# An S5 scan moved between mLSTM's steps in a two-layer hybrid decoder on eight cores

**Profile.** The page is one execution under the profiler, slowest core; times in us unless marked ns, Lnnn a source line. Parts: engine busy times, 40 slices in busy tenths (PEclk is TensorE's granted clock), DMA queues, the critical chain, the costliest instruction groups (busy, mean ns, idle before and its releaser), DMA issues.

```text
span 1323.8 us, 18897 instructions; the slowest of 8 cores (1311.0 to 1323.8 us)
## 1 busy us (share of the span) xinstructions
PE 892.2 (67%) x6700; PEld 431.1 (33%) x6700; DVE 764.2 (58%) x1409; ACT 493.5 (37%) x730; POOL 95.5 (7%) x90
## 2 busy tenths in 40 slices
...
DMA  9924343100026546271393350400003736441223
GB/s 174 242 67 109 71 106 50 17 1 1 0 25 51 89 89 203 99 172 64 127 186 123 107 113 32 65 3 1 1 2 33 66 79 119 158 155 68 89 102 129
DMA packets 85690, 112.21 MB, mean 85 GB/s; under 512 B 10016, under 2 KB 55264, under 8 KB 84576
## 3 DMA queue, kind: packets, MB, share of 16 engines
...
## 4 chain that ended last, share of the span: by engine, by line
PE 44%; DVE 27%; issue 11%; ACT 9%; DMA 6%; SPq 2%; DVEq 1%; ACTq 0%; POOLq 0%
PE ps L672 18%; PE ps L1023 7%; DVE s_F L1485 7%; PE ps L678 4%; DVE s_xb L1485 3%; DMA s_xb<-xT 2%; PE ps L690 2%; DVE s_hnT L1493 2%; DVE s_F L1853 2%; ACT L1182 2%; PE ps L697 2%; SPq L2239 2%; DVE s_F L1893 1%; ACT s_F L1182 1%; PE ps L887 1%
## 5 line engine op out<-in xcount | busy, mean ns | idle before, releaser
L672 PE MATMUL ps<-s_hnT,s_wch 128*128 128x512 bf16 x1536 | 408.7, 424 | 16.8 <-ACT s_F L1182 4.3
L672 PEld LDWEIGHTS ps<-s_hnT,s_wch 128*128 128x128 bf16 x1536 | 157.5, 107 | 233.3 <-issue 108.3
L1182 ACT ACT_TABLE_LOAD x88 | 112.9, 1283 | 199.4 <-PE ps L1107 70.0
L1023 PE MATMUL ps<-s_mix,s_wch 128*128 128x512 bf16 x512 | 130.5, 420 | 16.2 <-DVE s_mix L1485 12.1
L1182 ACT ACTIVATE s_F<-ps 128x512 f32<-128x512 f32 (+3 forms) x104 | 63.1, 659 | 106.5 <-PE ps L977 56.2
L1485 DVE TENSOR_TENSOR s_F<-ps,s_F 128x512 f32<-128x512 f32 (+1 forms) x96 | 59.1, 661 | 67.9 <-PE ps L672 52.4
L678 PE MATMUL ps<-s_wch,s_hnT 128*128 128x260 bf16 (+1 forms) x512 | 76.4, 309 | 28.5 <-DVE s_wch L1485 16.2
L1023 PEld LDWEIGHTS ps<-s_mix,s_wch 128*128 128x128 bf16 x512 | 53.7, 106 | 89.3 <-issue 42.1
L678 PEld LDWEIGHTS ps<-s_wch,s_hnT 128*128 128x128 bf16 x512 | 53.3, 109 | 44.4 <-issue 30.4
L1853 DVE TENSOR_TENSOR s_F<-s_mix,s_F 128x1024 f32<-128x1024 f32 x32 | 39.0, 1219 | 24.0 <-ACT s_F L1182 13.6
L1485 DVE TENSOR_TENSOR s_F<-s_F 128x256 f32<-128x256 f32 (+3 forms) x70 | 41.5, 623 | 19.5 <-ACT s_F L1304 17.4
...
## 6 DMA issues: line engine op xcount, KB each, us to landing
s_wch<-w_in POOLq DMA_DIRECT2D x12, 1024.0 KB, 15.4
s_F<-c_rope SPq DMA_DIRECT2D x8, 1024.0 KB, 7.1
...
s_hnT<-xT SPq DMA_DIRECT2D x2, 2048.0 KB, 14.0
...
```

What stands on the lines that cost most here:

```text
L672: ins = e.matmul(ps[:, :], lhsT=wb[:, kt, c0:c0 + 128], rhs=hnT[:, kt, ts(b)], start=(kt == 0), stop=(kt == 7))
L1023: ins = e.matmul(ps[:, :], lhsT=wo[:, kt, cc(dt_ % 4)], rhs=mix[:, kt, ts(b)], start=(kt == 0), stop=(kt == 7))
L1182: e.activation(out=out, in_=in_, func=func, **kw).then_inc(*R.emptied(key))
```

**Old kernel.**

| | us |
|---|---|
| median of 3 runs | 1325.74 |
| lowest, highest | 1323.16, 1344.05 |
| the profiled execution | 1325.3 |
| its span (slowest core, 4) | 1323.8 |
| spans of the eight cores | 1311.0 to 1323.8 |

**Reference program.**

```python
hn = _rms_norm(x, norm_w)
proj = jnp.einsum('btd,de->bte', hn, w_in)
ro, ret_new = _retention(rq, rk, heads(r_v, RET_HEADS), ret_s)
mh, c_new, n_new, m_new = _mlstm(...)
sy, s5r_new, s5i_new = _s5(s_u, s5_re, s5_im, a_re, a_im, log_dt, b_re, b_im, c_re, c_im, d)
sy = jax.nn.gelu(sy)
sy = sy * jax.nn.sigmoid(jnp.einsum('btc,ce->bte', sy, s5_w_glu))
s5_out = sy * jax.nn.silu(s_g)
mix = jnp.concatenate([ret_out, ml_out, s5_out, xa_out], axis=-1)
y = x + jnp.einsum('bte,ed->btd', mix, w_out)
```

**Modification.**

- `WSLOTS`: y1 moves to the slot of B, G to the slot of A and D. W5 becomes one work set, x5b two state buffers, both in the slot of B; T1 and T2 move to rows 2 and 3 of mix, and Bpad, sBB and the rest into row 5.
- `RS` now holds S5's coefficients too, cut into finer steps: s5d (ScalarE's Exp), s5c(0), s5t (ScalarE's Exp and Sin), s5c(1) to s5c(8).
- `S5` is the new side list of the mLSTM units: s5k, s5_samp, and the scan in steps s5v(p) (v and first turn), s5x(p) (scans, second turn) and s5y(k) (y of two p's).
- `weave` holds side steps back from x_inter to the next x_sqr or x_xo, and yields at the end what is left.
- In `ML_P` the projection mq(0) comes ahead of mi.
- ms(0) goes to the start of the last mLSTM unit, ms(1) behind x_mean; s5_gate(0) to (3) stand alone behind the last unit.
- GpSimd computes eight tables of 256 elements each (`table(l, p)`), with p from 4 on behind x5(p - 4); G is loaded behind them; A is loaded ahead of B. SyncE fetches u2 right after the samples' retention.

```diff
-WSLOTS = ((("A", 1), ("D", 1), ("Y", 0)), (("mem", 2), ("E", 1), ("O0", 1)), (("memT", 1), ("C", 1), ("O1", 1)), (("B", 1), ("G", 1)), (("F", 1),))
+WSLOTS = ((("A", 1), ("D", 1), ("G", 1)), (("mem", 2), ("E", 1), ("O0", 1)), (("memT", 1), ("C", 1), ("O1", 1)), (("B", 1), ("Y", 0)), (("F", 1),))
...
-ML_P = [("mf",), ("mi",), ("mq", 0), ("mq", 1), ("mk", 0), ("mk", 1), ("mv", 0), ("mv", 1), ("mo", 0), ("mo", 1), ("gate", 0), ("gate", 1)]
+ML_P = [("mf",), ("mq", 0), ("mi",), ("mq", 1), ("mk", 0), ("mk", 1), ("mv", 0), ("mv", 1), ("mo", 0), ("mo", 1), ("gate", 0), ("gate", 1)]
...
-S5_PREP = [("s5c", 0), ("s5c", 1), ("s5c", 2), ("s5c", 3), ("s5k",)]
-RS = [("rs", 0), ("rs", 1), ("memkv",)] + [("rs", i) for i in range(2, 8)]
+RS = [("s5d",), ("rs", 0), ("rs", 1), ("s5c", 0), ("memkv",), ("rs", 2), ("s5t",), ("rs", 3), ("s5c", 1), ("rs", 4), ("s5c", 2), ("rs", 5),
+      ("s5c", 3), ("s5c", 4), ("rs", 6), ("rs", 7)] + [("s5c", i) for i in range(5, 9)]
+S5 = [("s5k",), ("s5_samp",), ("s5v", 0), ("s5x", 0), ("s5v", 1), ("s5x", 1), ("s5v", 2), ("s5y", 0), ("s5x", 2), ("s5v", 3), ("s5x", 3), ("s5v", 4), ("s5y", 1),
+      ("s5x", 4), ("s5v", 5), ("s5x", 5), ("s5v", 6), ("s5y", 2), ("s5x", 6), ("s5v", 7), ("s5x", 7), ("s5y", 3)]
 XS = [("xs", 0), ("ms", 2), ("xk", 0), ("xk", 1), ("ms", 3), ("xk", 2), ("xk", 3), ("ms", 4), ("xk", 4), ("xk", 5), ("ms", 5), ("xk", 6), ("xk", 7), ("ms", 6),
       ("xm", 0), ("xm", 1), ("ms", 7), ("xm", 2), ("xm", 3), ("ms", 8), ("xm", 4), ("xm", 5)] + [("xv", c) for c in range(8)] + [("xe",)]
 
 
 def weave(main, side):
 
-    n, m, j = len(main), len(side), 0
+    n, m, j, held = len(main), len(side), 0, False
     for i, st in enumerate(main):
         yield st
-        while j < m and j * n < (i + 1) * m:
+        held = st[0] == "x_inter" or held and st[0] not in ("x_sqr", "x_xo")
+        while j < m and not held and j * n < (i + 1) * m:
             yield side[j]
             j += 1
+    yield from side[j:]
...
-        yield from weave(sum(units[NBLK:2 * NBLK], []), of(S5_PREP))
-        for st, side in zip(units[-1], of([("ms", 0), ("ms", 1)])):
-            yield from st
-            yield side
-        for k in range(4):
-            yield "s5_pair", l, k
-            yield "s5_gate", l, k
-        yield "s5_samp", l
+        units[-2][1:1] = of([("ms", 0)])
+        yield from weave(sum(units[NBLK:2 * NBLK], []), of(S5))
+        yield from units[-1][0]
+        yield "ms", l, 1
+        yield from units[-1][1]
+        for b in range(NBLK):
+            yield "s5_gate", l, b
...
-    W5 = [[F[8], F[9], F[10]], [F[11], s5ob[:, 0:512], s5ob[:, 512:1024]]]
+    w5f = wch[3][:].rearrange("p a b -> p (a b)").bitcast(F32)
+    W5 = [w5f[:, 512 * j:512 * j + 512] for j in range(3)]
+    x5b = [w5f[:, 1536 + 256 * j:1792 + 256 * j].bitcast(BF16).rearrange("p (r j) -> p r j", r=2) for j in range(2)]
...
-                e.wait_ge(*mixed(l, 1, NBLK - 2))
+                e.wait_ge(*R.empty(("num", l, 1, NBLK - 2, 1)))
...
+        def s5v(l, p):
+            a_, b_, c_ = W5
+            cos = AP(Tb.tensor, Tb[:, p % 4, 0, :].offset, [list(Tb.ap[0]), [0, 2], [1, 256]])
+            sin = Tb[:, p % 4, 1, :]
+            if p == 0:
+                e.wait_ge(*R.full(("gt", l, 0, NBLK - 1, 1)))
+            if p == 1:
+                e.wait_ge(*S.o_ysd.at(l))
+            if p < 2:
+                e.memset(x5b[p][:, :, 0:1], 0.0).then_inc(*V.up())
+            e.wait_ge(*S.tab.at(l, p))
+            key = ("sv", l, p)
+            e.wait_ge(*R.full(key))
+            e.wait_ge(*V.now())
+            tt(h2(a_), h2(bk(key)[:, :]), cos, ALU.mult).then_inc(*V.up())
+            tt(b_[:, LO], bk(key)[:, HI], sin, ALU.mult).then_inc(*V.up())
+            tt(b_[:, HI], bk(key)[:, LO], sin, ALU.mult).then_inc(*R.emptied(key))
+            e.wait_ge(*R.empty(key))
+            tt(a_[:, LO], a_[:, LO], b_[:, LO], ALU.add).then_inc(*V.up())
+            tt(a_[:, HI], a_[:, HI], b_[:, HI], ALU.subtract).then_inc(*V.up())
+
+        def s5x(l, p):
+            a_, b_, c_ = W5
+            cos = AP(Tb.tensor, Tb[:, p % 4, 0, :].offset, [list(Tb.ap[0]), [0, 2], [1, 256]])
+            sin = Tb[:, p % 4, 1, :]
+            rb = rho[:, p:p + 1].to_broadcast([128, 256])
+            e.wait_ge(*V.now())
+            for hf in (LO, HI):
+                e.tensor_tensor_scan(out=c_[:, hf], data0=rb, data1=a_[:, hf], initial=0.0, op0=ALU.mult, op1=ALU.add).then_inc(*V.up())
+            e.wait_ge(*V.now())
+            tt(h2(a_), h2(c_), cos, ALU.mult).then_inc(*V.up())
+            tt(b_[:, LO], c_[:, HI], sin, ALU.mult).then_inc(*V.up())
+            tt(b_[:, HI], c_[:, LO], sin, ALU.mult).then_inc(*V.up())
+            e.wait_ge(*V.now())
+            if p >= 2:
+                e.wait_ge(*R.full(("sy", l, p // 2 - 1, 1)))
+            for ri, op_ in ((0, ALU.subtract), (1, ALU.add)):
+                o = 256 * ri
+                tt(x5b[p % 2][:, ri, 1:256], a_[:, o:o + 255], b_[:, o:o + 255], op_).then_inc(*(V.up() if ri == 0 else S.x5.up(l, p)))
+            for ri, op_ in ((0, ALU.subtract), (1, ALU.add)):
+                o = 256 * ri + 255
+                tt(s5o[:, ri, p:p + 1], a_[:, o:o + 1], b_[:, o:o + 1], op_).then_inc(*(S.s5o.up(l) if (p, ri) == (7, 1) else V.up()))
+            if p == 7:
...
+        def table(l, p):
+            a16 = [AP(rs2, r * 256 + p * 32 + 16, [[TB, 128], [1, 16], [0, 16]]) for r in range(2)]
+            b16 = [AP(rs2, r * 256 + p * 32, [[TB, 128], [0, 16], [1, 16]]) for r in range(2)]
+            tmp = (T1, T2)[p % 2][:, 768:1024].rearrange("p (a b) -> p a b", a=16)
...
             wload("C", l, W[:, 768:1280])
-            e.wait_ge(*R.full(("rsc", l)))
+            e.wait_ge(*S.opart.at(l, 0))
+            e.memset(Yp.rearrange("p g r x -> p (g r) x")[:, :, 0:112], 0.0).then_inc(*S.yz.up(l))
             e.wait_ge(*R.full(("gt", l, 0, NBLK - 1, 1)))
             wload("D", l, W[:, 1280:1792])
-            wload("G", l, W[:, 2304:2816])
-            e.wait_ge(*S.opart.at(l, 0))
-            e.memset(Yp.rearrange("p g r x -> p (g r) x")[:, :, 0:112], 0.0).then_inc(*S.yz.up(l))
             e.wait_ge(*S.e5.at(l, 1))
             e.wait_ge(*R.full(("kk", l, 1, 1)))
-            tables(l, 0)
+            for p in range(8):
+                if p >= 4:
+                    e.wait_ge(*S.x5.at(l, p - 4))
+                table(l, p)
+            e.wait_ge(*R.full(("msc", l)))
+            wload("G", l, W[:, 2304:2816])
             e.wait_ge(*R.full(("msh", l)))
-            e.wait_ge(*R.empty(("mk_", l, NBLK - 1, 1)))
             wload("O0", l, d_wout[l][:, 0:512])
             wload("O1", l, d_wout[l][:, 512:1024])
-            tables(l, 1)
-            e.wait_ge(*S.x5.at(l, 3))
+            e.wait_ge(*S.x5.at(l, 7))
...
+            e.wait_ge(*S.o_u[0].at(l))
+            e.wait_ge(*S.o_st.at(l, 0))
+            e.wait_ge(*S.opart.at(l, 0))
+            for s_ in range(8):
+                e.dma_start(out=u2[16 * s_:16 * s_ + 16], in_=ud[l][s_].rearrange("(g c) j -> c g j", c=16)).then_inc(*S.ld_u.up(l, s_))
```

258 lines of the change are left out of this document (95 added, 163 removed).

**Predicted.** No engine was taken to bound the whole (TensorE 67% busy, VectorE 58%). Per layer -53.8 + 22 + 9 + 1.5 = -21.3; twice, and 3.6 once, is -46 from 1325.3: 1279 us, range 1243 to 1320.

**Outcome.** New time over old: 0.9609, so faster.

The changed kernel took 1271.74 us (median of four runs, 1269.65 to 1277.62) beside 1323.16 to 1325.74 of the kernel before: ratio 0.9609, 95% interval 0.9548 to 0.9671, faster. The forecast was 1279.0, in a range of 1243 to 1320: 46 us less, where it became 54. The profiled execution took 1269.83 us, and its slowest core is core 1. Slow executions, mostly ones in which the cores of one die had a lower granted clock, are left out (1344.05 and 1373.5 us of the kernel before, 1277.8 of e1, 1286.0 of e6), and of e10's single one (1301.46 us, a clock of 0.81 on cores 4 to 7) only cores 0 to 3 are compared.

The account below looks back on a forecast made before the run.

Parts of the forecast that it names:

- Ahead of attention: From the last mLSTM products to attention's first projection: 80.35 us become 26.6, 53.8 less per layer.
- mLSTM units: The four mLSTM units take in the scan and lose the coefficients: 163.3 us against 141.3, 22 more per layer.
- The waits for banks that Gelu holds: In mLSTM units, s5y and s5_samp hold two of three shared banks, so x_sc comes some 3 us later.
- The collision: VectorE operations wait for GpSimd's table operations while mLSTM blocks one and two run: 5 us per layer.
- Retention: Coefficient work fits mostly into VectorE's waits in retention, but stalls and table loads add 9 us per layer.
- the samples' steps: In retention, side steps ahead of state products or scores stall TensorE: two stalls at 3.5 us each per layer.
- Queues: Later GpSimd loads delay attention's first product by 1.5 us per layer; an earlier SyncE load saves 3.6 once.
- the 3.6: Layer 1's VectorE wait for the sample state's load vanishes as SyncE loads it early: 3.6 us saved once.
- A: Rival: the scan hides almost fully in the mLSTM units, -42 us per layer, 1237 us; chance 0.17.
- B: Rival: scan moved, not hidden, VectorE bounding the units; mLSTM 34, retention 17, 1318 us; chance 0.19.
- C: Rival: TensorE starves in mLSTM units and stays at its lower clock, 60 us per layer at most; chance 0.06.
- D: Rival: attention waits for weights G, queued behind the last table, 10 us per layer, 1299 us; chance 0.06.

Follow-up runs that it names:

- e1: Changed kernel with GpSimd issuing the first two cache loads ahead of the output weights: 1259.13 to 1267.31 us, ratio 0.9548.
- e6: Changed kernel with s5t and rs(2) exchanged, so s5t stands ahead of the second retention block's transposes: 1258.1 us in the profiled execution.
- e10: Changed kernel with mi back ahead of the first mq: 1278.7 us against 1258.4 on cores 0 to 3, one execution.
- e2: Changed kernel with Copy in place of Gelu in the four s5y steps, which alters the output: 1267.22 us in one execution.
- e7: Changed kernel with GpSimd issuing two of each table's six operations (wrong angles): first two mLSTM units lost 5.0 of 94.4 us, in layer 1 6.5 of 92.0.
- e8: Changed kernel with B loaded ahead of A in the first layer, as before the change: 1264.72 us in one execution.
- e3: Changed kernel with the S5 scan moved back behind the last mLSTM unit, ahead of the gate projections: 1332.65 us, ratio 1.0078.
- e4: Changed kernel with each layer's first four tables computed at once, in operations of 1024 elements, not 256: 1271.85 us in one execution.

**Why the prediction was right, and where its terms were off.**

**Ahead of attention, predicted 80.35 to 26.6.** It was 28.41, of four parts: x_mean 2.74 (420.24 to 422.98), ms(1) 7.94, x_var 1.6, then 64 gate matmuls in 16.1 (432.5 to 448.65), where I had 2.75, 5.9, 0.9 and 17. ms(1) was the miss. Here are the windows of ms(1) and of the gates in the changed kernel, and ms(1) in the one before:

```profile
422.90:430.90 8.00, 8.00 (x66) 7.88 (x66) 0.88 (x2) 1.23 (x2) 0.00 (x0) 0.50 0.84 259
432.50:448.60 16.10, 14.57 (x66) 6.37 (x65) 3.78 (x10) 10.44 (x17) 1.80 (x3) 0.97 0.91 80
```

```profile
408.41:414.40 5.99, 5.99 (x67) 5.87 (x68) 2.70 (x4) 1.90 (x4) 0.00 (x0) 0.69 0.09 13
```

The same matmuls ran at a granted clock of 0.50, the lower level of 1.2 GHz, and not 0.69. In the kernel before, the 24 larger matmuls of ms(0) stood ahead of them, the clock was at 1.00 from 404 to 410 us, and ms(1) began in that; now ms(0) has moved, and the clock is at 0.50 from 414 to 432 us, behind 2.42 us in which TensorE waited for VectorE. That the one is the cause of the other is my reading; no run puts ms(0) back. No projection waited for a DMA, as said.

**mLSTM units, predicted 163.3.** They took 162.8 on this core, with VectorE busy for 118.2 and the granted clock from 0.77 to 0.96. That the sum held is luck: its terms missed both ways. The waits for banks that Gelu holds, 3 us in each of five places, cost at most 2.5 to 2.7 us per layer in all (e2). The collision, put at 5, cost 5.0 to 6.5 for two thirds of the operations alone (e7), so the whole is more; it is also why VectorE's busy total fell by 11.1 and not 20. And s5k, which I counted as 4.3 us of VectorE work, is a stretch of 12.9 us in which TensorE and VectorE take turns and TensorE pauses twice. Window and waits of the changed kernel:

```profile
257.48:270.35 12.87, 6.87 (x262) 4.70 (x263) 5.72 (x18) 2.22 (x3) 1.79 (x3) 0.71 0.01 3
```

```profile
262.77 2.16 DVE L1491 SCALAR_TENSOR_TENSOR s_mix<-s_kf,s_s5d,ps 128x128 bf16<-128x128 f32 x8 [3.89 <-PE ps L1073]
268.19 2.16 DVE L1491 SCALAR_TENSOR_TENSOR s_mix<-s_kf,s_s5d,ps 128x128 bf16<-128x128 f32 x8 [3.26 <-PE ps L1073]
```

Without the pauses VectorE's two waits there are 1.84 and 0.91 us (core 7, layer 1), and the first unit is 48.0; the units then sum to 157.4, 6 under the forecast. With them the first unit was 53.3 us and not 45.6, while the second was 41.3 with the collisions (42.8 without them in the forecast), the third 38.2 (39.6) and the fourth 30.0 (30.3).

**Retention, predicted +9.** It was +8.0 / +5.3, nearly all in the second unit (30.0 to 38.0, 31.1 to 38.0). The parts of the term were mis-sized: I gave 2 us, for two table loads, to s5t and 7 to the samples' steps; moving s5t gave back 5.9 / 6.6 in that unit (e6), and its stretch has three loads.

**Queues, predicted +1.5 per layer and -3.6 once.** This step failed as a description. VectorE stood 20.9 and 21.2 us for the first cache loads, not 0 to 6. What it cost was small all the same: at most 3.2 / 1.5 us (e1), since ScalarE's reading of the queries comes little earlier. Its wait for the samples' state in layer 1 is gone, but that attention took 107.2 us against 107.3, so the 3.6 were not given back.

**What had no term.** The order of mi and mq(0) was in the diff, and I gave it nothing. Undone, it costs 5.3 / 4.2 us in retention's last unit, and about 20 us in all on cores 0 to 3 of one execution (e10), so the forecast's agreement may owe that much to a step it did not have. s5k's pauses had none either, about 6 us in eleven of sixteen layers, the other way. First scores come 4.6 us earlier (A's place explains at most 3 of it, e8), and the way from one layer to the next takes 2.7 us less; no run tried that one, and it stays open.

**The rivals.** A is refuted by e3: half the scan is paid. B had the right sign for each part, but not the size: it put 34 and 17 us on the units and on retention, and they took 22.3 / 19.6 and 8.0 / 5.3. C: no core had a lower mean clock than before (0.838 to 0.849 against 0.823 to 0.837). D: no such wait. The rule of the Trainium skill (SBUF — State Buffer, section "SBUF: two separate sides"), an exclusive lock for a whole instruction, agrees with e4: four VectorE operations of 128x128 took 1.85 us beside operations of 256 elements and 3.39 beside 1024. A cut of the tables into quarters neither saves nor adds more than a microsecond or two per layer.
